# Wider rows for sample states, separated rows for staged weights, and a reordered copy at the passage to the MLP

### What does this kernel compute?

```python
hp = rmsnorm(xp, norm_mix_w[l])
mp, sr_p, sh_p = mixer(hp, pos_p, zero_ret, zero_hg, w_in[l], ..., w_out[l])
hs = rmsnorm(xs, norm_mix_w[l])
ms, sr_s, sh_s = mixer(hs, pos_s, state_ret[l], state_hgrn[l], w_in[l], ..., w_out[l])
xp = xp + mp
xs = xs + ms
hp = rmsnorm(xp, norm_ffn_w[l])
xp = xp + jnp.square(jax.nn.relu(hp @ w_up[l])) @ w_down[l]
# the same for xs; then a final rmsnorm of both
```

### What does the change do?

`w_out`, `w_up` and `w_down` are laid out by the host in rows of 2,048 values with 64 unused values after each, and the staging reads the rows without the gaps. The states' inputs and outputs are ordered by head and half, then by partition, so that one transfer has 8 x 128 values in one run per partition. At the passage, ScalarE does the second tile's copy of transposes before the third tile's square.

```diff
+ROW = 2048
+GAP = 64
...
-    sret = din("sret", [16, 4, 128, 128])
-    shg = din("shg", [16, 4, 128, 128])
+    sret = din("sret", [4, 2, 128, 8, 128])
+    shg = din("shg", [4, 2, 128, 8, 128])
...
-    w_out = din("w_out", [128, 8, D])
-    w_up = din("w_up", [8, 128, 8, 512])
-    w_down = din("w_down", [8, 128, 4, D])
+    w_out = din("w_out", [128, 4, ROW + GAP])
+    w_up = din("w_up", [8, 128, 2, ROW + GAP])
+    w_down = din("w_down", [8, 128, 2, ROW + GAP])
...
-                sp.dma_start(out=S0f[u % 5], in_=src[8 * half:8 * half + 8, h, :, :].rearrange("j p v -> p j v")).then_inc(d_s0[u % 5], 16)
+                sp.dma_start(out=S0f[u % 5], in_=src[h, half]).then_inc(d_s0[u % 5], 16)
...
-                sp.dma_start(out=dst[8 * half:8 * half + 8, h, :, :].rearrange("j p v -> p j v"), in_=S0f[u % 5]).then_inc(d_s1[u % 5], 16)
+                sp.dma_start(out=dst[h, half], in_=S0f[u % 5]).then_inc(d_s1[u % 5], 16)
...
-                    g.dma_start(out=wu_s[n], in_=w_up[n]).then_inc(d_stu, 16)
+                    g.dma_start(out=wu_s[n].rearrange("p (a k) n -> p a (k n)", a=2), in_=w_up[n, :, :, 0:ROW]).then_inc(d_stu, 16)
...
-                    g.dma_start(out=wo_s, in_=w_out).then_inc(d_sto, 16)
+                    g.dma_start(out=wo_s.rearrange("p (a k) n -> p a (k n)", a=4), in_=w_out[:, :, 0:ROW]).then_inc(d_sto, 16)
...
-                    g.dma_start(out=wd_s[n - 9], in_=w_down[n - 9]).then_inc(d_std, 16)
+                    g.dma_start(out=wd_s[n - 9].rearrange("p (a f) n -> p a (f n)", a=2), in_=w_down[n - 9, :, :, 0:ROW]).then_inc(d_std, 16)
...
             copy_h2T(0, 0)
+            copy_h2T(0, 1)
             norm2(0, 2)
-            copy_h2T(0, 1)
             copy_h2T(0, 2)
```

More of the change, by code:

```diff
@@ L96, in build_nc @@
     shp = dout("shp", [4, 128, 128])
-    srs = dout("srs", [16, 4, 128, 128])
-    shs = dout("shs", [16, 4, 128, 128])
+    srs = dout("srs", [4, 2, 128, 8, 128])
+    shs = dout("shs", [4, 2, 128, 8, 128])
     wu_s = nc.dram_tensor("wu_s", [8, 128, 8, 512], BF16, kind="Internal").ap()
@@ L1555 @@
     cst = _consts()
+    apart = lambda w, a: np.ascontiguousarray(np.pad(w.reshape(w.shape[:-2] + (a, ROW)), [(0, 0)] * (w.ndim - 1) + [(0, GAP)]))
     bc = lambda v, n: np.ascontiguousarray(np.broadcast_to(asf(v).reshape(1, -1), (128, n)))
@@ L1558 @@
         "w_in": np.ascontiguousarray(asf(w_in)[0].reshape(8, 128, 8, 512).transpose(2, 1, 0, 3)),
-        "w_out": np.ascontiguousarray(asf(w_out)[0].reshape(8, 128, D).transpose(1, 0, 2)),
-        "w_up": np.ascontiguousarray(asf(w_up)[0].reshape(8, 128, 8, 512).transpose(2, 1, 0, 3)),
-        "w_down": np.ascontiguousarray(asf(w_down)[0].reshape(8, 4, 128, D).transpose(0, 2, 1, 3)),
+        "w_out": apart(asf(w_out)[0].reshape(8, 128, D).transpose(1, 0, 2), 4),
+        "w_up": apart(asf(w_up)[0].reshape(8, 128, 8, 512).transpose(2, 1, 0, 3), 2),
+        "w_down": apart(asf(w_down)[0].reshape(8, 4, 128, D).transpose(0, 2, 1, 3), 2),
         "nmixT": np.ascontiguousarray(asf(norm_mix_w)[0].reshape(8, 128).T),
@@ L1567 @@
     shared.update(cst)
+    halves = lambda s: np.ascontiguousarray(s.reshape(2, 8, 4, 128, 128).transpose(2, 0, 3, 1, 4))
+    joined = lambda s: s.transpose(1, 3, 0, 2, 4).reshape(16, 4, 128, 128)
     in_maps = []
@@ L1572 @@
         m["x"] = np.ascontiguousarray(xc)
-        m["sret"] = np.ascontiguousarray(state_ret[0, 16 * c:16 * c + 16])
-        m["shg"] = np.ascontiguousarray(state_hgrn[0, 16 * c:16 * c + 16])
+        m["sret"] = halves(state_ret[0, 16 * c:16 * c + 16])
+        m["shg"] = halves(state_hgrn[0, 16 * c:16 * c + 16])
         in_maps.append(m)
@@ L1582 @@
     hg_p = np.stack([r["shp"] for r in rs], axis=0)[None]
-    ret_s = np.concatenate([r["srs"] for r in rs], axis=0)[None]
-    hg_s = np.concatenate([r["shs"] for r in rs], axis=0)[None]
+    ret_s = np.concatenate([joined(r["srs"]) for r in rs], axis=0)[None]
+    hg_s = np.concatenate([joined(r["shs"]) for r in rs], axis=0)[None]
     return (y_prompt.astype(f32), y_sample.astype(f32), ret_p.astype(f32), hg_p.astype(f32),
```

### What does the profiler show before the change?

How to read it: one execution, slowest core, us unless ns; L and a number is a source line. 1 busy time by engine, 2 the same in 40 slices (tenths; PEclk the granted TensorE clock), 3 DMA queues, 4 the chain that set the end, 5 groups by cost and what they waited for, 6 DMA issues and landing times.

```text
span 986.5 us, 20066 instructions; the slowest of 8 cores (969.0 to 986.5 us)
## 1 busy us (share of the span) xinstructions
PE 891.6 (90%) x7007; PEld 544.5 (55%) x7007; DVE 453.1 (46%) x682; ACT 433.3 (44%) x776; POOL 288.2 (29%) x305
## 2 busy tenths in 40 slices
PE   0569988989699999799999999999998999889996
PEld 0527756667476677375446544654554445544762
DVE  3477774876477886721224113421354117721512
ACT  2126765876467877533115212421374124422321
POOL 0014543654344554222003200310154105610220
PEclk9759998999899999999999999999998999999999
DMA  8972999899950002958347934796478975995791
GB/s 258 337 261 49 119 120 130 108 119 127 124 105 24 24 2 78 326 195 277 129 171 229 309 145 172 227 306 249 156 219 266 306 265 195 246 332 202 219 361 81
DMA packets 60484, 186.62 MB, mean 189 GB/s; under 512 B 4386, under 2 KB 38306, under 8 KB 45220
## 3 DMA queue, kind: packets, MB, share of 16 engines
q1 hardware_dynamic: 59540, 166.47, 51.5%
q0 software_dynamic: 848, 18.88, 17.0%
HBM read 186.38 MB, written 36.70 MB: 226 GB/s over the span
## 4 chain that ended last, share of the span: by engine, by line
PE 63%; DMA 16%; issue 7%; ACT 7%; DVE 4%; POOL 1%; SPq 0%; DVEq 0%; ACTq 0%; POOLq 0%
PE ps L927 24%; PE ps L907 18%; PE ps L624 9%; DMA wf<-w_in 6%; PE ps L800 6%; DMA xt<-x 5%; DMA shs<-S0f 3%; PE ps L628 2%; DMA srs<-S0f 2%; ACT hT L1269 1%; PE ps L873 1%; POOL Sr L531 1%; DVE rt L1047 1%; DMA S0f<-sret 1%; DVE rt L1048 1%
## 5 line engine op out<-in xcount | busy, mean ns | idle before, releaser
L927 PE MATMUL ps<-wring,aT 128*128 128x512 bf16 x1088 | 239.6, 379 | 0.0
L907 PE MATMUL ps<-h2T,wring 128*128 128x384 bf16 (+1 forms) x1488 | 238.3, 320 | 0.0
L907 PEld LDWEIGHTS ps<-h2T,wring 128*128 128x128 bf16 x1488 | 145.7, 99 | 84.5 <-issue 4.5
L599 POOL TENSOR_TENSOR aT<-rl 128x384 bf16<-128x384 f32 (+1 forms) x96 | 80.5, 839 | 379.7 <-ACT rl L1437 379.3
L927 PEld LDWEIGHTS ps<-wring,aT 128*128 128x128 bf16 x1088 | 106.1, 98 | 126.1 <-issue 0.2
L624 PE MATMUL ps<-hT,win 128*128 128x128 bf16 x2176 | 143.1, 227 | 33.4 <-ACT hT L1269 13.8
L1437 ACT ACTIVATE rl<-ps 128x384 f32<-128x384 f32 (+1 forms) x192 | 89.6, 472 | 154.1 <-PE ps L907 151.6
L624 PEld LDWEIGHTS ps<-hT,win 128*128 128x128 bf16 x2176 | 134.0, 102 | 42.0 <-issue 41.8
L628 PE MATMUL ps<-win,hT 128*128 128x512 bf16 x544 | 134.0, 391 | 10.8 <-DVE win L979 10.8
L1170 DVE TENSOR_TENSOR aT<-rl 128x384 bf16<-128x384 f32 (+1 forms) x96 | 66.8, 704 | 127.1 <-ACT rl L1437 126.4
L628 PEld LDWEIGHTS ps<-win,hT 128*128 128x128 bf16 x544 | 50.6, 100 | 71.1 <-issue 17.8
(11 more groups left out here) (128 smaller groups left out, 1071.7 us busy)
## 6 DMA issues: line engine op xcount, KB each, us to landing
wring<-wu_s SPq DMA_DIRECT2D x48, 1024.0 KB, 6.0
wring<-wd_s SPq DMA_DIRECT2D x48, 1024.0 KB, 10.5
wf<-w_in SPq DMA_DIRECT2D x16, 1024.0 KB, 10.6
xt<-x SPq DMA_DIRECT2D x17, 512.0 KB, 11.8
Xb<-x SPq DMA_DIRECT2D x17, 512.0 KB, 10.8
y<-Xb SPq DMA_DIRECT2D x17, 512.0 KB, 9.2
wu_s<-w_up POOLq DMA_DIRECT2D x8, 1024.0 KB, 19.9
wd_s<-w_down POOLq DMA_DIRECT2D x8, 1024.0 KB, 29.1
```

The source lines that it names most:

```text
L599: g.tensor_tensor(out=aT[:, f, 0:n], in0=rl[m % 4][:, 0:n], in1=rl[m % 4][:, 0:n], op=ALU.mult).then_inc(g_aT, 1)
L907: mm = pe.matmul(ps[bank][:, 0:n], lhsT=wup[w % NR][:, kc, (f % 4) * 128:(f % 4 + 1) * 128], rhs=h2T[:, kc, 0:n], start=kc == 0, stop=kc == 7)
L927: mm = pe.matmul(ps[2 * l + half], lhsT=aT[:, 4 * q + f, l * 128:(l + 1) * 128], rhs=wdn[w % NR][:, f, half * 512:(half + 1) * 512], start ...
```

### How fast was the old version?

| what | value |
|---|---|
| median of three runs | 983.96 us |
| profiled execution: its own time / span of its slowest core | 988.09 us / 986.5 us |
| spans of the eight cores in that execution | 969.0 to 986.5 us |
| busy: TensorE, VectorE, ScalarE, GpSimd | 90%, 46%, 44%, 29% |
| mixer stage, to its last tile (core of the page) | to about 395 us |
| passage | about 395 to 429 us |
| sample states' blocks, up projection | 705.8 to 762.7 us and 816.7 to 873.4 us |

### What was expected?

TensorE was taken to set the end over the MLP, with the gains where it idles: staging 17, states 7 and passage 2 us, together 26, so 984 - 26 = 958 us, range 945 to 972 us.

### Did it help?

Run time went down by 1.1%.

The changed kernel took 972.52 us (median, 969.84 to 973.16) beside 983.13 us before: a ratio of 0.9888 (95% interval 0.9856 to 0.9919), so 11 us faster, where 26 us were forecast; the time lies just above the range of 945 to 972 us. Times and ratios of the changed kernels leave out executions in which the cores of one die show a lower granted clock.

The account below looks back on a forecast made before the run.

Parts of the forecast that it names:

- the staging: Weight copies under the mixer: of some 18 us excess TensorE idle and some 7 us of low clock, 17 us back.
- fetches beside the x tiles: Under the mixer, instruction fetches, like x tiles, wait behind long staging packets as each engine alternates between queues; within the 17 us.
- Packets by bytes: Weight copies under the mixer: rows apart cut a packet to 4 KB, about 0.6 us if time goes by bytes.
- slack behind the staging: After 282 us the weight copies have time to spare, since DMA falls to 0.12 there.
- the feared slowdown: Weight packets cost 3.2 us at any size, up weights take 400 us, kernel about 1,080 us; chance of slower 0.07.
- The states: Sample-state loads and stores in 4 KB rows: half of TensorE's 13.5 us wait for casts back, 7 us.
- The passage: Mixer to MLP: second copy placed before the third square starts some 2 us earlier; TensorE waited 3.7 us; 2 us gained.

### Why the forecast had the right sign and too much of it

**The main cause.** The kernel got 11 us faster, not 26, because the staging (the transfers that copy the MLP's and the output projection's weights under the mixer), for which 17 us were forecast, gave 5. Seven mixer tiles under it took 155.1 us before and 150.2 us after (mean of the cores), where seven of the later tiles take 132.3 us. Most of what was left there is the price of late instruction fetches beside the staged bytes: with 4.19 MB staged instead of 18.88 the same tiles took 136.0 us and the whole kernel 953.88 us, while rows of half the length, with all the bytes, left the tiles at 150.2 us.

**The step that failed** was to put TensorE's loss under the staging (19.5 of 140 us idle on the page's core, and a lower clock) down to the length of the staging's packets, so that packets an eighth as long would give 17 us back. For x tiles the length did matter: loads issued under the staging took up to 46.0 us to land, and at most 15.4 us with 4 KB packets. The Trainium skill says in "DMA: Bandwidth & Descriptors", section "Queues, rings and completion order", that a DMA engine takes turns between queues packet by packet; the fall with the packet agrees. But the x tiles are loaded ahead, and a late one held TensorE on one core alone, the page's, which was the slowest. There the chain that ended last (start, us) and TensorE's wait were:

```profile
221.05 45.27 DMA xt<-x
...
PE ps L655 <- ACT rsh L1341: 7.3, 1, 7.3
```

ScalarE's norm of the late tile stood ahead of an instruction that TensorE needed. So 7.3 of the 19.5 us that the forecast was read from were of a kind that the other seven cores did not have.

TensorE mostly stood at "issue", which means that it waited for nothing that the profile shows: 15.8 us per core within the seven tiles before and 12.8 us after. Over those tiles and eight cores, 35 of its gaps were longer than 1.5 us before and 33 after; in 34 (the other is the late x tile) and in all 33, a 16 KB instruction packet arrived within the gap. So these are read as instruction fetches that come late while the sixteen DMA engines are full (share 0.99 from 142 to 282 us on core 1). TensorE in the changed kernel, core 1:

```profile
151.27 0.61 PE L629 MATMUL ps<-hT,win 128*128 128x128 bf16 x8
155.71 2.28 PE L629 MATMUL ps<-hT,win 128*128 128x128 bf16 x24 [3.83 <-issue]
```

It stops in the middle of one projection, with nothing to wait for; the packet ran from 153.1 to 154.4 us. With packets an eighth as long these waits fell from 15.8 to 12.8 us, with packets of half that length only to 12.5 us, but with 4.19 MB staged to 3.0 us. The clock belongs to the same bill: after the larger gaps the granted clock went from 2.4 to 1.2 GHz for some 3 to 7 us, 15.4 us per core within the seven tiles before and 11.9 us after. On core 1 it stood at 0.96 of full over 142 to 282 us with the change, and at 1.00 with 4.19 MB staged. Of the 4.9 us that the staging gave, 2.9 us are thus shorter issue waits, 0.8 us other waits (the late x tile, spread over eight cores), and the rest lies in matmuls, more of which ran at the higher clock. The forecast did name fetches beside the x tiles, but let both go by packet length.

**Packets by bytes, slack behind the staging.** Both were right. The forecast's 22 KB and 3.2 us per staging packet had 272 packets of 4 bytes averaged in; the others went from 4.6 us for 32 KB to 0.57 us for 4 KB, and the last staged piece landed between 281 and 288 us on every core, before and after. So the feared slowdown, in which a packet costs its 3.2 us whatever its size, did not come. Yet the same fact, the unchanged share of the engines (17.0 to 17.1%), spoke against the 17 us.

**The states.** 7 us were forecast, half of the 13.5 us that TensorE waited for the casts of the sample states. On that core the wait did fall by 7.0 us, but it was the core with the longest such wait; the mean of the cores fell from 9.7 to 7.0 us. The two up projections with states together gained 3.8 us in the mean, and up to 11.5 us on one core (113.5 to 102.0 us); with the states' layout changed alone the kernel gained 3 us. About 102.0 us is the floor that seven of the eight cores reached; four had stood within about 1 us of it before. What the new layout removes is a hold on SyncE's queue: behind a store of states in 1,024 rows the next issue took 3.5 us in the median, behind one in 128 rows 0.4 us, and 1,024 short rows added to each transfer brought the hold (3.2 us) and 106.6 us for the two projections back. The Trainium skill says in "DMA: Bandwidth & Descriptors", section "Issuing engines are not separate DMA queues", that the time to initiate a DMA is usually small beside the DMA itself. Here it was 4.08 us in one such issue beside some 8 us to land, so for these issues the measurement decides otherwise. Whether the hold or the packets' time in the engines made the states late was not told apart: eight 512-byte packets take 0.24 us, one of 4 KB 0.19 us on average, and the added short rows took as much more of the engines as the narrow states had (some 13 us each).

**The passage.** At the passage from the mixer to the MLP 2 us were forecast for an earlier copy of the second tile's transposes; it fell from 17.6 to 15.5 us in the mean, and TensorE's wait for that copy from 3.7 to 1.6 us. No cost of the third tile's later square shows there.

**What stays open.** Whether a late fetch waits in a DMA engine's queue or in memory behind it was not told apart, nor whether it is the bytes or the mere presence of the staging queue: with 4.19 MB staged, staging was also under way for less time. What keeps the later loads of states waiting with narrow rows, the hold or the engines, is open too.

### What carries over to other kernels?

Before pricing a remedy for a slow background transfer, look at what the compute engine was waiting for: a wait marked "issue" in the middle of a run of equal instructions, with an instruction packet arriving in it, points to a late fetch. Here packets an eighth as long shortened the sum of such waits from 15.8 to 12.8 us per core, and 4.19 instead of 18.88 MB under way to 3.0 us. Look at every core, too: the slowest one's waits need not be the others'. If packet times scale with bytes and the engines' share stays, cutting packets buys fairness between queues (x loads landed in at most 15.4 instead of 46.0 us), not room. On a queue that issues many transfers, count the rows of each: a wide layout in DRAM that makes one run per partition takes the hold from whatever is issued next.

### What did the runs show of the hardware?

- Instruction fetches were hidden when the DMA engines had room (ten 16 KB instruction packets and 1.3 us of idle time in 108 us, DMA share 0.16) and not when they were full (33 gaps of 1.6 to 4.4 us over eight cores' seven tiles, DMA share 0.99). The Trainium skill says in "Runtime: NRT & Kernel Launch", section "Instruction fetch mechanics", that a crossing of a 16 KiB boundary is mostly hidden; the first number agrees, the second does not, and for full engines the measurement decides.
- SyncE's next issue behind a load and a store of 512 KB took 3.5 us in the median when each had 1,024 rows of 512 bytes, 0.4 us with 128 rows of 4 KB, and 3.2 us with 128 rows and a transfer of 1,024 rows of 32 bytes behind each: it went by rows, not by bytes.
- The staging took the same time of the engines with packets of 32, 4 and 2 KB (17.0, 17.1 and 17.6% of sixteen engines' span for 18.88 MB).
